# A hybrid decoder layer on 8 cores: a bound of three queued weight blocks, and another order of the MLP's up and down blocks

**Trace summary.** How to read it: one execution, slowest core, us unless ns; L and a number is a source line. 1 busy time by engine, 2 the same in 40 slices (tenths; PEclk the granted TensorE clock), 3 DMA queues, 4 the chain that set the end, 5 groups by cost and what they waited for, 6 DMA issues and landing times.

```text
span 300.0 us, 8912 instructions; the slowest of 8 cores (293.2 to 300.0 us)
## 1 busy us (share of the span) xinstructions
PE 256.1 (85%) x4015; PEld 236.6 (79%) x4015; DVE 142.1 (47%) x302; ACT 88.3 (29%) x192; POOL 9.4 (3%) x33
## 2 busy tenths in 40 slices
PE   0789999989999989999899999754976786599982
PEld 0589999889999989999778998753976776588951
DVE  2692625897736486768847311014042043023443
ACT  4671521724202234102735212014212111023132
POOL 8101000000000000000000000000000000000000
PEclk9978889997989999999999999796799799979997
DMA  7999995209976533499133689999999999900001
GB/s 168 289 283 371 334 341 202 73 8 293 304 267 185 178 140 115 147 291 298 69 130 111 219 251 278 343 328 335 343 300 313 334 338 334 321 25 2 2 2 35
DMA packets 20258, 65.24 MB, mean 217 GB/s; under 512 B 3379, under 2 KB 3515, under 8 KB 20221
## 3 DMA queue, kind: packets, MB, share of 16 engines
q1 hardware_dynamic: 20221, 64.68, 67.6%
HBM read 64.41 MB, written 0.26 MB: 216 GB/s over the span
## 4 chain that ended last, share of the span: by engine, by line
PE 73%; DVE 9%; issue 8%; ACT 4%; DMA 3%; SPq 1%; DVEq 0%; ACTq 0%
PE ps L1205 29%; PE ps L1196 8%; PE ps L1197 7%; PE ps L1198 7%; PE ps L1617 6%; DMA x<-x_t_d 3%; PE ps L1186 3%; PE ps L1420 2%; DVE conv L870 2%; PE ps L1473 1%; DVE weights_lo L793 1%; PE ps L1500 1%; PE ps L1331 1%; PE ps L1470 1%; PE ps L1502 1%
## 5 line engine op out<-in xcount | busy, mean ns | idle before, releaser
L1196 PE MATMUL ps<-x_hi,weights_hi 128*128 128x264 f32 (+1 forms) x208 | 65.1, 313 | 10.7 <-DVE weights_lo L793 9.5
L1197 PE MATMUL ps<-x_lo,weights_hi 128*128 128x264 f32 (+1 forms) x208 | 62.1, 298 | 0.0
L1198 PE MATMUL ps<-x_hi,weights_lo 128*128 128x264 f32 (+1 forms) x208 | 61.9, 298 | 0.0
L1205 PE MATMUL ps<-x_t,block 128*64 128x66 f32 x1408 | 49.3, 234 | 14.4 <-issue 13.1
L1205 PEld LDWEIGHTS ps<-x_t,block 128*64 128x64 f32 x1408 | 48.2, 148 | 13.3 <-issue 12.7
L1196 PEld LDWEIGHTS ps<-x_hi,weights_hi 128*128 128x128 f32 (+1 forms) x208 | 41.5, 199 | 13.2 <-issue 8.9
L1197 PEld LDWEIGHTS ps<-x_lo,weights_hi 128*128 128x128 f32 (+1 forms) x208 | 41.8, 201 | 0.1
L1198 PEld LDWEIGHTS ps<-x_hi,weights_lo 128*128 128x128 f32 (+1 forms) x208 | 41.5, 200 | 0.0
L1161 DVE SCALAR_TENSOR_TENSOR act<-ffn_tanh,ffn_conv 128x128 f32<-128x128 f32 x11 | 3.2, 292 | 49.6 <-ACT ffn_tanh L762 49.6
L751 ACT ACTIVATE ffn_conv<-ps,halved_gate_taps 128x64 f32<-128x64 f32 x22 | 7.7, 400 | 61.7 <-PE ps L1205 61.7
L1617 PE MATMUL ps<-block,act 128*64 128x256 f32 x176 | 23.5, 409 | 1.2 <-DVE act L1163 1.2
(11 more groups left out here) (224 smaller groups left out, 356.8 us busy)
## 6 DMA issues: line engine op xcount, KB each, us to landing
block<-w_up_d SPq DMA_DIRECT2D x44, 512.0 KB, 11.3
block<-w_dn_d SPq DMA_DIRECT2D x22, 512.0 KB, 13.2
block<-w_out_d SPq DMA_DIRECT2D x16, 512.0 KB, 5.4
block<-w_xs_d SPq DMA_DIRECT2D x8, 512.0 KB, 10.6
block<-w_z_d SPq DMA_DIRECT2D x8, 512.0 KB, 14.0
x<-x_t_d SPq DMA_DIRECT2D x8, 264.0 KB, 8.3
block<-w_uq_d SPq DMA_DIRECT2D x4, 512.0 KB, 6.8
block<-w_q_d SPq DMA_DIRECT2D x4, 384.0 KB, 10.1
```

Source lines behind the costliest of these rows:

```text
L1196: mm(out, hi[:, w], xhi[:, k, c0:c1], start=k == 0, stop=False)
L1197: mm(out, hi[:, w], xlo[:, k, c0:c1], start=False, stop=False)
L1198: ins = mm(out, lo[:, w], xhi[:, k, c0:c1], start=False, stop=k == KD - 1)
L1205: ins = mm(ps[h * OWN:(h + 1) * OWN, bank, c:c + width], w[:, h * OWN:(h + 1) * OWN], rhs, start=start, stop=stop, skip_group_check=True)
```

**Timings so far.**

- median of the timed runs: 301.74 us (301.62 to 301.87, 2 runs)
- the profiled execution's own time: 301.7 us
- its span (core 7, the slowest): 300.0 us
- the spans of the other cores: 293.2 to 297.3 us
- PE busy: 256.1 us, 85% of the span
- DVE, ACT busy: 142.1 us (47%), 88.3 us (29%)
- DMA: 65.24 MB, mean 217 GB/s

**Reference program.**

```python
def causal_dwconv(x, w, b):            # y[t] = sum of w[i] * x[t - (k-1) + i], + b, per channel
    ...
def conv_ffn(h, w_up, conv_w, conv_b, w_down):
    u = causal_dwconv(h @ w_up, conv_w, conv_b)      # w_up: 1024 x 5632
    g, v = jnp.split(u, 2, axis=-1)
    return (jax.nn.silu(g) * v) @ w_down             # w_down: 2816 x 1024

def reference(...):
    ...
    mix = jnp.concatenate([rms_norm(attn, attn_out_norm[l]), ssm], axis=-1) @ w_out[l]
    h = h + rms_norm(mix, norm_mix_post[l])
    hn = rms_norm(h, norm_ffn_pre[l])
    h = h + rms_norm(conv_ffn(hn, w_up[l], ffn_conv_w[l], ffn_conv_b[l], w_down[l]), norm_ffn_post[l])
    return h[:, N_META:]
```

**Modification.** Four things are changed.

1. From block B0 on, each `load(i)` also waits until block i-3 has landed, so at most three weight blocks are under way.
2. The MLP's blocks come and are used in another order: two up blocks, one down block, two up blocks, one down block. Block dn(2c-3) stands inside chunk c, and dn(2c-2) behind it, so the down blocks follow one chunk behind and not two. Three down blocks are left for the end.
3. In the last chunk the two halves of the product (one g tile and one v tile each) go through taps, tanh and gate one after the other, with banks of their own, and the last two down blocks wait for one half each. ACT takes the tanh of chunk c-1 ahead of the first taps of chunk c.
4. The output is scaled and written by columns (128 rows by 256, twice, with four DMAs) in place of by rows (64 by 512, twice, with two DMAs).

```diff
@@ STREAM
-    + [(name, D, False) for c in range(UPC + 2)
-       for name in [f"up{4 * c + i}" for i in range(4) if c < UPC] + [f"dn{2 * c - 4 + i}" for i in range(2) if c > 1]]
+    + [(name, D, False) for c in range(UPC)
+       for name in [f"up{4 * c}", f"up{4 * c + 1}"] + [f"dn{2 * c - 3}"] * (c > 1) + [f"up{4 * c + 2}", f"up{4 * c + 3}"]
+       + [f"dn{2 * c - 2}"] * (c > 0)]
+    + [(f"dn{j}", D, False) for j in range(KF - 3, KF)]
...
+QUEUED = 3
@@ SyncE, load(i)
+                if i >= AT["B0"]:
+                    sp.wait_ge(*landed(STREAM[i - QUEUED][0]))
                 sp.dma_start(ring[PLAN[i]][:, 0:width], weights[name]).then_inc(s_land[PLAN[i]], 16)
@@ SyncE, the end
             for h in range(2):
+                c0, c1 = PIECES[h]
                 sp.wait_ge(s_y, h + 1)
-                sp.dma_start(y_t[:, h * BANK:(h + 1) * BANK], y_out[h * OWN:(h + 1) * OWN, :]).then_inc(s_out, 16)
+                for b in range(2):
+                    sp.dma_start(y_t[:, b * BANK + c0:b * BANK + c1], y_out[b * OWN:(b + 1) * OWN, c0:c1])\
+                        .then_inc(s_out, 16)
@@ ScalarE
-            for c in range(UPC + 1):
-                if c < UPC:
-                    first_taps(c)
+            for c in range(UPC):
                 if c:
                     ...                                  (wait for the taps of chunk c-1)
                     sc.activation(th[b % 2][:, :, :], cv[b % 2][:, 0:2, :], ACT.Tanh).then_inc(s_fth, 1)
+                first_taps(c)
...
+            for i in range(2):
+                b = UPC - 1
+                act.wait_ge(s_fconv, UPC + i)
+                act.wait_ge(s_actf, b - 1)
+                sc.activation(th[b % 2][:, i, :], cv[b % 2][:, i, :], ACT.Tanh).then_inc(s_fth, 1)
@@ VectorE
-            for c in range(UPC):
+            for c in range(UPC - 1):
                 ffn_chunk(c)
                 gate(c)
+            last_tile(0)        (four taps of one g and one v tile, as in ffn_chunk)
+            last_gate(0)        (as gate, 64 columns wide)
+            last_tile(1)
+            last_gate(1)
@@ TensorE
+            def down_block(j):
+                pe.wait_ge(s_actf, j // 2 + 1)
+                down(j, (0, 1)).then_inc(s_used, 1)
-            for c in range(UPC + 1):
-                if c < UPC:
-                    up(c)
+            for c in range(UPC):
+                up(c, (0, 1))
+                if c > 1:
+                    down_block(2 * c - 3)
+                up(c, (2, 3))
+                if c > 0:
+                    down_block(2 * c - 2)
...
-                if c > 1:
-                    pe.wait_ge(s_actf, c - 1)
-                    for j in (2 * c - 4, 2 * c - 3):
-                        down(j, (0, 1)).then_inc(s_used, 1)
+            down_block(KF - 3)
             pe.wait_ge(s_actf, UPC)
-            last = (KF - 2, KF - 1)
-            for j in last:
-                ins = down(j, (0,))
-            ins.then_inc(s_down, 1)
-            for j in last:
-                down(j, (1,)).then_inc(s_used, 1)
+            down(KF - 2, (0, 1)).then_inc(s_used, 1)
+            pe.wait_ge(s_actf, UPC + 1)
+            down(KF - 1, (0,)).then_inc(s_down, 1)
+            down(KF - 1, (1,)).then_inc(s_used, 1)
```

More of the change, by code:

```diff
@@ L329, in layer, with up_bank @@
             sem(n) for n in ("down_piece_done", "y_piece_squared", "y_squares_summed", "rstd_last", "y_out_ready"))
+        def up_bank(c, t):
+            return UP_BANKS[(c + (t % 2 if c == UPC - 1 else 0)) % 4]
         def landed(name):
@@ L450, in _ @@
             for h in range(2):
+                c0, c1 = PIECES[h]
                 sp.wait_ge(s_y, h + 1)
-                sp.dma_start(y_t[:, h * BANK:(h + 1) * BANK], y_out[h * OWN:(h + 1) * OWN, :]).then_inc(s_out, 16)
-            sp.wait_ge(s_out, 32)
+                for b in range(2):
+                    sp.dma_start(y_t[:, b * BANK + c0:b * BANK + c1], y_out[b * OWN:(b + 1) * OWN, c0:c1])\
+                        .then_inc(s_out, 16)
+            sp.wait_ge(s_out, 64)
         @block.gpsimd
@@ L744, in first_taps @@
                     act.wait_ge(s_actf, b - 1)
-                src, dst = ps[:, UP_BANKS[b % 4], :], cv[b % 2]
-                for i in range(4):
+                dst = cv[b % 2]
+                for i in (0, 1, 2, 3) if b < UPC - 1 else (0, 2, 1, 3):
                     j = 2 * b + i % 2
@@ L750, in first_taps @@
                                 vec[:, V_FB + KF + j:V_FB + KF + j + 1]))
+                    src = ps[:, up_bank(b, i), :]
                     sc.activation(dst[:, i, :], src[:, i * WIN + 2:i * WIN + 2 + OWN], ACT.Identity, scale=w, bias=bias)\
                         .then_inc(s_tap, 1)
-            for c in range(UPC + 1):
-                if c < UPC:
-                    first_taps(c)
+            for c in range(UPC):
                 if c:
@@ L1163, in gate, with last_tile, last_gate @@
                 ve.tensor_tensor(a, a, dst[:, 2:4, :], ALU.mult).then_inc(s_actf, 1)
-            for c in range(UPC):
+            def last_tile(i):
+                b = UPC - 1
+                j = 2 * b + i
+                src, dst = ps[:, up_bank(b, i), :], cv[b % 2]
+                dve.wait_ge(s_tap, 4 * b + 2 + 2 * i)
+                for t in (1, 0):
+                    for p in (i, 2 + i):
+                        w = vecf[:, t, j:j + 1] if p < 2 else \
+                            vec[:, V_FW + t * CF + KF + j:V_FW + t * CF + KF + j + 1]
+                        ins = ve.scalar_tensor_tensor(dst[:, p, :], src[:, p * WIN + t:p * WIN + t + OWN], w, dst[:, p, :],
+                                                      ALU.mult, ALU.add)
+                        if t == 0 and p > 1:
+                            ins.then_inc(s_fconv, 1)
+                        else:
+                            step(ins)
+                    if t:
+                        done()
+            def last_gate(i):
+                b = UPC - 1
+                dst, a = cv[b % 2], act_t[:, 2 * b + i, :]
+                dve.wait_ge(s_fth, UPC + i)
+                dve.wait_ge(s_fconv, UPC + i)
+                step(ve.scalar_tensor_tensor(a, th[b % 2][:, i, :], 1.0, dst[:, i, :], ALU.add, ALU.mult))
+                done()
+                ve.tensor_tensor(a, a, dst[:, 2 + i, :], ALU.mult).then_inc(s_actf, 1)
+            for c in range(UPC - 1):
                 ffn_chunk(c)
                 gate(c)
+            last_tile(0)
+            last_gate(0)
+            last_tile(1)
+            last_gate(1)
             dve.wait_ge(s_gain, 32)
@@ L1175, in _ @@
             done()
[L1176 to L1179, removed]
+            for c0, c1 in PIECES:
+                ve.scalar_tensor_tensor(y_out[:, c0:c1], y_out[:, c0:c1], col(ST_LAST + 4), h1_own[:, c0:c1], ALU.mult,
+                                        ALU.add).then_inc(s_y, 1)
         @block.tensor
@@ L1592, in _, with up @@
             ins.then_inc(s_nss, 1)
[L1594 to L1598, removed]
+            def up(c, blocks):
+                if c >= 4 and blocks[0] == 0:
+                    pe.wait_ge(s_fconv, c - 3 + (c == UPC - 1))
+                for i in blocks:
                     name = f"up{4 * c + i}"
@@ L1606, in up @@
                             c0 = kk * BANK + t * P
-                            ins = halves(UP_BANKS[c % 4], t * WIN, WIN, w[:, c0:c0 + P], x2[:, 2 * i + kk, :],
-                                         i == 0 and kk == 0 and t == 0, i == 3 and kk == 1)
+                            ins = halves(up_bank(c, t), t * WIN, WIN, w[:, c0:c0 + P], x2[:, 2 * i + kk, :],
+                                         i == 0 and kk == 0 and t <= (c == UPC - 1), i == 3 and kk == 1)
                     ins.then_inc(s_used, 1)
```

**Effect.** The edit saved 4.0% of the run time.

The changed kernel takes 287.77 us (median of 11 runs) against 299.49 us for the kernel before on the same chips: ratio 0.9598, with an interval of 0.9554 to 0.9642. It is faster by 4%. The forecast was 283.0 us, 0.938 of 301.74; the measured time lies inside the range of 277 to 294, 0.8 us above the forecast's own range of 279 to 287. Some executions are slower, with a low clock on one die (304.57 us is the worst of these 11); they are in the medians and not in the ratios.

The account below looks back on a forecast made before the run. The prediction took PE's waits for its own program, travelling by the same DMA engines as the weights, to bound the kernel late on. 301.7 - 17.0 (stalls) - 3.0 (clock) + 1.3 (end) = 283.0 us, range 277 to 294.

Parts of the forecast that it names:

- What bounds the kernel: Late in the kernel, 183 to 265 us: PE stalls ten times, 19.0 us, for its own program, delayed by weight loads.
- Stalls, −17.0 us: PE's waits for its program after 183 us: of 19.0 us, 2.0 stay with three blocks under way, so -17.0 us.
- The clock, −3.0 us: PE's slow stretches behind stalls, in parts at 1.2 GHz, go with the stalls: -3.0 us.
- The supply, 1.7 us per block and hidden up to 1.80: Weight loads from 188.0 us on: at 1.7 us per block the last lands at 268.8 us, without delaying PE.
- third rival: Weight supply becomes the bound: at 1.95 us per block the last lands at 280.6, total 289.9 us; 17 in 100.
- The new order, 0,: MLP block order: the 4.8 us product wait is covered by 5.9 us of other blocks, so 0.
- the end, +1.3: After the last up block: halves, one down block fewer behind, two ahead, output by columns; together +1.3 us.
- No effect of depth (303.0 us): Queue depth doesn't matter to instruction packets: all 19.0 us of stalls stay, the end costs 1.3, 303.0 us; 12 in 100.
- Half of the stalls (292.0 us, 9.5 of 19.0): Late PE stalls: only 9.5 us go, and 1.5 us of clock, giving 292.0 us; 12 in 100.
- Slower, by the supply through SP's wait: SP's wait for block i-3 from 181 us on: supply at 2.27 us per block, 305.1 us; 7 in 100.

**Why the prediction was right, and where it missed.**

**What bounds the kernel.** Right. The ten stalls were waits for the kernel's own program behind the weights: each ends 2.3 to 2.8 us behind a packet of the program, the bound alone takes more than half of their time away, all but the bound leaves them, and in the mean of the cores they grow with the depth up to six.

**Stalls, −17.0 us.** Right in sign and kind, mis-sized: 5.6 us stayed of 19.0 and not 2.0, so the term was −13.4, and 7.0 to 9.0 us stay in kernels that ran at full clock. I had argued that a packet's delay shrinks by 2 us or more and is then hidden under 5.1 us of work. It does shrink, from 8.1 to about 5.6 us between pieces, but that is longer than 5.0 us of work, not shorter.

**The clock, −3.0 us.** This step failed; the clock gave back 0.3 us. Behind the first stalls it came as I had said: 126 records took 5.50 us before, at 1.2 GHz in part, and 3.89 us after, 1.6 us less. But between the first and the last up block PE's busy time rose from 64.56 to 67.79 us, of which two more down blocks are 1.95 and the clock the other 1.3: what 0.81 cost, less the 1.1 us won on the first 211 records of the MLP, which took 8.68 us before, in part at 1.2 GHz, and 7.60 after. I had named a clock that stays low as what would make the prediction wrong, but had thought of 1.2 GHz. The rows that I took for the stretch without stalls had the answer: its clock of 0.91 holds 5 us at 0.81, with PE busy throughout.

**How this adds up.** The last up block ended at 273.8 us and not at 269.1, 4.7 us late: 3.6 by the stalls and 2.7 by the clock, less 1.6 us that no term of mine had. These 1.6 us were there when PE came to the attention part of the out projection (attn_t), at 184.99 in place of 186.54 us. The cores of before come there between 182.0 and 186.5 us, and its slowest core was the last of them, so this is luck of the execution that was traced. The zero operand shows besides that stalls and clock aren't to be added: with the slow clock taken away the stalls grow, and the time falls by 0.4% only.

**The supply, 1.7 us per block and hidden up to 1.80.** The size is off: 1.80 us by the latency of 5.4 us, and 1.81 by the landings (the block at the same place in the list landed at 187.4 us, the last at 273.6 in place of 268.8), with 285 GB/s where I had said 310. In the changed kernel PE still waited for no block, since it was itself late; on core 7 of the bound alone PE did wait, 2.5 us in all. So the third rival was half true. It isn't what set the end of the changed kernel, but had stalls and clock come as I priced them, PE would have met it: no end before 283.4 us, hardly above my 283.0.

**The new order, 0,** and **the end, +1.3.** Right as far as it was tried: all but the bound gives 1.0008 (0.9972 to 1.0044), where +1.3 us is 1.004, and the end was 12.0 us long where 12.2 were predicted. Under the bound no run tells their effect from that of another chip.

**The rivals.** No effect of depth (303.0 us) is refuted by the kernels two, three and four deep. Half of the stalls (292.0 us, 9.5 of 19.0) is no kernel here: three deep lies below it and four deep, with 13.5 us in the mean and 294.69 us, above. Slower, by the supply through SP's wait, is what two deep does, at 2.35 us per block. The rival's sum would give 309 us for that, 1.024, and 1.0517 was measured, so it was priced too low.

**What to carry to other kernels.**

Where an engine with a long unrolled program stalls every so many instructions with nothing to wait for, look at what its program's packets travel behind: a bound on the loads in flight, here three blocks of 512 KB, bought 4 to 5%. Choose the bound where the stalls and the supply meet: two lost 5%, four won 2%, six won under 1%. Keep it to the last load. Before adding up gains of a busier PE, ask what it then runs into, here the clock of 0.81 and the supply, and look for it in the stretches of the old trace where PE is already busy without a break: 0.81 was there.

**What the runs showed of the hardware.**

- The time to landing of a 512 KB block with all eight cores loading, read on the slowest: 4.7 us two deep, 5.4 three deep, 9.4 six deep, 13 unbounded. The supply takes 2.35, 1.80 and 1.57 us per block at two, three and six, and 1.67 unbounded.
- PE's stalls for its program, late in the kernel, in the mean of the cores: 1.3, 6.0, 13.5 and 17.0 us at two, three, four and six deep, 17.3 to 18.5 unbounded. PE's next matmul starts 2.3 to 2.8 us behind the program's packet.
- A granted clock of 0.81 on two cores or more, for 14 to 60 us of the MLP, in five of the seven traced kernels that were three deep to the end with operands of their own, and on no core once the operand was zero; and in the kernel before, for 17 and 5 us in the two stretches shown, where its PE was busy without a break.
- At that clock a record of a float32 matmul of the MLP takes 45.2 ns in place of 39.2, 15% more where the clocks are 23% apart.
